# Constant products on TensorE between the router's logits, counts and totals

### What is the reference?

```python
def moe(x2d, w_router, b_router, w_gu, b_gu, w_dn, b_dn):      # x2d 264 x 1024
    logits = x2d @ w_router + b_router                         # 264 x 32
    top_vals, top_idx = lax.top_k(logits, TOP_K)               # 4 of 32
    gates = softmax(top_vals)
    # each expert e, for the tokens that chose it:
    h = xb @ w_gu[e] + b_gu[e]                                 # 1024 -> 2048
    g, up = minimum(h[:, 0::2], 7), clip(h[:, 1::2], -7, 7)
    act = (up + 1) * (g * sigmoid(1.702 * g))
    y = act @ w_dn[e] + b_dn[e]                                # 1024 -> 1024
    # out[token] += gate * y
```

### What was edited?

Four groups of products are put into TensorE's stream, 4, 4, 6 and 2 of them. Each multiplies the constant identity (128 x 128) with 256 columns of constants and writes to the second half of a bank of PSUM that no instruction reads at that time. They carry no waits and no signals.

```diff
+            def keep_running(n, bank):
+
+                for _ in range(n):
+                    pe.matmul(ps[:, bank, 256:512], ident, con[:, 0:256], start=True, stop=True)
+
             out_quarters(1).then_inc(S["outp_s"], 1)
             out_tile(0)
             quarter_rows()
...
             logits(0)
+            keep_running(4, 1)
             logits(1)
+            keep_running(4, 1)
             count_before(0)
             logits(2)
             count_before(1)
+            keep_running(6, 3)
             count_before(2)
 
             for m, j in enumerate(SEQ):
                 mm = pe.matmul(ps[:, 4, E:2 * E], cc("ones", 0, ROWS[j]), msk[0:ROWS[j], j, :],
                                start=(m == 0), stop=(m == NT - 1))
             mm.then_inc(S["posd"], 1)
+            keep_running(2, 7)
```

### What does the profiler show before the change?

The page is one execution under the profiler, slowest core; times in us unless marked ns, Lnnn a source line. Parts: engine busy times, 40 slices in busy tenths (PEclk is TensorE's granted clock), DMA queues, the critical chain, the costliest instruction groups (busy, mean ns, idle before and its releaser), DMA issues.

```text
span 1142.6 us, 13128 instructions
## 1 busy us (share of the span) xinstructions
PE 1074.8 (94%) x4810; PEld 423.4 (37%) x4810; DVE 338.3 (30%) x666; ACT 156.4 (14%) x278; POOL 17.9 (2%) x37
## 2 busy tenths in 40 slices
PE   3979888999999999999999999999999999999996
PEld 2866445333333333333333333333333323232322
DVE  2386548313131313131313131303131221213132
ACT  2317222010101010101010101010110101010100
POOL 1300000000000000000000000000000000000000
PEclk9998896899999999999999999999999999999998
DMA  9903225899999999999999999999999999999992
GB/s 347 375 14 78 91 91 218 346 409 424 422 422 424 422 422 425 424 424 424 424 424 422 424 425 423 422 425 423 424 423 424 424 423 424 424 424 422 424 422 101
DMA packets 60354, 422.11 MB, mean 369 GB/s; under 512 B 7369, under 2 KB 7593, under 8 KB 11158
## 3 DMA queue, kind: packets, MB, share of 16 engines
q1 hardware_dynamic: 58656, 418.10, 88.5%
q0 software_dynamic: 1136, 2.71, 0.7%
q10 hardware_dynamic: 534, 0.92, 0.2%
HBM read 420.43 MB, written 2.33 MB: 370 GB/s over the span
## 4 chain that ended last, share of the span: by engine, by line
PE 66%; DMA 15%; SPq 10%; DVE 4%; ACT 2%; issue 2%; ACTq 1%; DVEq 0%
PE ps L1402 25%; DMA ring<-in_w_gate_up_dram 15%; PE ps L1430 15%; SPq L255 8%; PE ps L1364 8%; PE ps L1446 4%; PE ps L1098 4%; PE ps L1259 3%; PE ps L1410 2%; PE ps L1121 2%; SPq L258 1%; PE ps L1128 1%; PE ps L1381 1%; ACT ring L486 1%; DVE regC L720 1%
## 5 line engine op out<-in xcount | busy, mean ns | idle before, releaser
L1402 PE MATMUL ps<-ring,regA 128*64 128x512 f32 x1536 | 341.5, 594 | 10.7 <-DMA ring<-in_w_gate_up_dram 10.3
L1402 PEld LDWEIGHTS ps<-ring,regA 128*64 128x64 f32 x1536 | 108.5, 137 | 236.0 <-issue 201.3
L1430 PE MATMUL ps<-ring,regA 128*64 128x512 f32 x768 | 177.4, 605 | 0.8 <-issue 0.7
L1048 DVE TENSOR_SCALAR regA<-ps 128x512 f32<-128x512 f32 x32 | 22.1, 691 | 423.8 <-PE ps L1410 423.8
L596 ACT ACTIVATE regA<-regA 128x512 f32<-128x512 f32 x32 | 20.1, 629 | 666.5 <-DVE regA L1048 666.5
L1062 DVE COPY regA<-ps 64x512 f32<-64x512 f32 x64 | 44.1, 688 | 205.5 <-PE ps L1430 204.5
L1364 PE MATMUL ps<-regA 128*128 128x512 f32 (+1 forms) x192 | 100.3, 649 | 0.0
L1430 PEld LDWEIGHTS ps<-ring,regA 128*64 128x64 f32 x768 | 53.0, 138 | 99.2 <-issue 97.4
L1446 PE MATMUL ps<-regA 128*128 128x512 f32 (+1 forms) x136 | 68.2, 626 | 0.0
L1364 PEld LDWEIGHTS ps<-regA 128*128 128x128 f32 (+1 forms) x192 | 32.3, 194 | 67.0 <-issue 67.0
L1042 DVE TENSOR_TENSOR x_row<-x_row,ps 128x512 f32<-128x512 f32 x68 | 42.3, 682 | 3.3 <-PE ps L1446 2.6
(11 more groups left out here) (276 smaller groups left out, 746.7 us busy)
## 6 DMA issues: line engine op xcount, KB each, us to landing
ring<-in_w_gate_up_dram SPq DMA_DIRECT2D x192, 1024.0 KB, 26.2
ring<-in_w_down_dram SPq DMA_DIRECT2D x96, 1024.0 KB, 26.2
hT_t<-in_w_gate_up_dram SPq DMA_DIRECT2D x16, 1024.0 KB, 26.6
regA<-in_w_gate_up_dram SPq DMA_DIRECT2D x16, 1024.0 KB, 27.0
regC<-in_w_gate_up_dram SPq DMA_DIRECT2D x16, 1024.0 KB, 27.2
regD<-in_w_gate_up_dram SPq DMA_DIRECT2D x16, 1024.0 KB, 27.6
regA<-in_w_down_dram SPq DMA_DIRECT2D x8, 1024.0 KB, 26.8
regC<-in_w_down_dram SPq DMA_DIRECT2D x8, 1024.0 KB, 27.0
```

Source lines behind the costliest of these rows:

```text
L1048: dve.tensor_scalar(g_sb, gu[:, 0::2], LIMIT, None, ALU.min).then_inc(m_g, 1)
L1402: mm = pe.matmul(ps[64 * h:64 * h + 64, 1 + n, :], xT[:, kt, 64 * odd:64 * odd + 64], w[:, 1024 * h + 512 * n:1024 * h + 512 * n + 512], s ...
L1430: mm = pe.matmul(ps[64 * n:64 * n + 64, 4, :], actT[:, j, 64 * h:64 * h + 64], w[:, 1024 * t + 512 * n:1024 * t + 512 * n + 512], start=(s ...
```

### What were the times without the change?

| | |
|---|---|
| median of 3 runs | 1144.62 us (1144.36 to 1147.15) |
| the profiled execution | 1144.44 us, span 1142.6 us |
| TensorE busy | 1074.8 us (94%), mean granted clock 0.974 |
| VectorE, ScalarE busy | 338.3 us (30%), 156.4 us (14%) |
| DMA | 422.11 MB, mean 369 GB/s |
| router's first logits to the end of the totals | 164.84 to 183.9 us |
| first expert's first product | 196.52 us |
| granted clock, 160 to 165, 165 to 170, 170 to 190 us | 1.00, 0.87, 0.50 |
| granted clock, 190 to 195, 195 to 210 us | 0.74, 1.00 |
| rate of the DMA, 185 to 190, 190 to 195, 195 to 200 us | 115, 2, 16 GB/s |

### What was predicted before the run?

The kernel was taken to hang on TensorE and VectorE in turn, later on weight transfers. Gather -5.0, counts and totals -1.8, transposes -0.8, first group +0.8, fourth +0.7 gave -6.1 us; forecast 1138.8 us, range 1136 to 1146.

### Faster or slower?

Run time stayed within half a per cent, down by 0.3%.

With the change the kernel takes 1140.67 us (median of 20 runs, 1137.02 to 1144.10), against 1144.76 us before (median of 20 runs, 1139.55 to 1147.15). The ratio is 0.997, with a 95% interval of 0.9959 to 0.9982: faster by about 0.3%. The difference of the medians is 4.1 us. Both kernels spread over about 7 us from run to run, which is more than the gain.

A forecast was written before the change was run, and what follows sets the result against it.

The forecast's parts named there:

- What brings the first expert forward brings the end forward by about as much: From first expert to end, bound by weight transfers: the end was claimed to move about as much as the first expert.
- Gather at full clock, -5.0 us: Six gather products before the first expert: 10.28 us at half clock, claimed 5.3 at full clock, so -5.0 us.
- Counts and totals at full clock, -1.8 us: Counts and totals (1.76 and 1.74 us), claimed to lose about 0.9 us each at full clock; -1.8 in the sum.
- Transposes -0.8 us: Router transposes at full clock, claimed to bring VectorE's copy about 0.8 us earlier relative to the mask.
- first group +0.8 us: First added group, claimed to delay the second tile's transposes, and with them VectorE's chain, by about 0.8 us.
- Fourth group +0.7 us: Last added group, ahead of the gather: claimed to add at most 0.9 us, entered in the sum as +0.7.
- The second and third mostly fill waits: Second and third added groups, 1.8 and 2.6 us at full clock, claimed to run mostly while TensorE waits for VectorE.
- if the clock holds: Condition on the -6.1 us sum: TensorE's granted clock stays full; the stretch of counts and totals was named as thin.
- one chance in four: Clock fall in counts and totals, claimed to return part of the gather's loss; chance about one in four.
- The way to slower: Clock falls anyway, added products cost 0.86 us each, gather pushed back some 6 us: about 1150 us; slower given 0.12.

### Why was the prediction right?

The prediction was 1138.8 us, range 1136 to 1146, 70% for faster by over 0.3%. Measured was 1140.67 us, 4.1 us less than before instead of the 6.1 us that its sum named or the 5.8 us that it forecast. Two things make the number a weak test: the range also holds the time before, 1144.76 us, and the ratio of 0.997 (0.9959 to 0.9982) lies on the line of 0.3%, so whether the gain is over 0.3% isn't settled. The mechanism is the better test.

The main cause of the gain: TensorE's granted clock, which was 0.50 ahead of and through most of the gather in the kernel before (the gather is the products that fetch the first two experts' rows). The third group, 6 products of 256 columns in TensorE's wait for the last mask, brings it back to 1.00 ahead of the gather, which then takes 5.9 us instead of 10.3. With this group alone the kernel took 1139.01 us against 1145.09 us before (ratio 0.9954, 0.9939 to 0.9968). With only the two groups of 4 it took 1145.69 against 1144.98 us (1.0007, 0.9998 to 1.0017), with the gather at 10.15 us. With the third group cut to 3 products the clock came back only in the gather (7.82 us), and the time was 1144.36 against 1145.09 us. That it is the clock, and not the order or the filled wait, is shown by the same 16 products with 2 rows in place of 128: TensorE was fully busy, the clock stayed at 0.50, the gather took 10.21 us and the kernel 1152.31 us (1.0063, 1.0048 to 1.0078).

Point by point:

- "What brings the first expert forward brings the end forward by about as much": right in the profile of the change, and only roughly in general. From the first expert's first product to the end of the span were 946.1 us before and 946.1 with it. With the products of 2 rows the first expert came 7.6 us later and the end 7.1. But in the six other kernels that were profiled the distance was 942.8 to 945.6 us, so it moves by as much as the change wins. The clock falls a second time in the first expert pair, and in the two kernels with the shortest distances (third and fourth group 942.8 us, third group alone 943.2) it was back after 6.8 us instead of the 10.2 of all others.
- Gather at full clock, -5.0 us: it was 5.73 us instead of 10.09 along the chain of instructions that wait for each other, -4.4 us. This term was 0.6 too large.
- Counts and totals at full clock, -1.8 us: 1.76 us instead of 3.31 along the same chain, -1.6 us.
- Transposes -0.8 us and first group +0.8 us: the first mask came 0.7 us later, measured from the first tile's transposes, and the last mask 0.1 us earlier (16.98 against 17.07 us). The two cancelled as said.
- Fourth group +0.7 us: 0.95 us. It wasn't needed: the third group alone kept a gather of 6.00 us.
- "The second and third mostly fill waits", in a sum given "if the clock holds": this step failed for the third group. The clock didn't hold. It fell at 178 us, after waits of 0.88 and 0.31 us, transposes, and small products (32 columns wide), and the third group took 5.49 us, not 2.6. Along the chain the counts began 19.13 us after the first transposes, not 17.12 as before, so 2.0 us were lost (2.1 behind the mask, less the 0.1 by which the mask came earlier). -4.4 - 1.6 + 1.0 + 2.0 makes -3.0 us, and the stage from the first logits to the first expert measured -2.96. The prediction did give one chance in four to a fall, but placed it behind the third group, in the counts and totals, where it would have shortened the gain in the gather.
- The way to slower (the clock falls anyway, each product costs 0.86 us, 1150 us) was sized nearly right: the products of 2 rows did that. They took up to 0.95 us each, and the kernel 1152.31 us.

Could the missing 2 us be had? Not simply. With three more products before the last logits the third group took 2.86 us and ended before the mask, but the clock fell after counts and totals instead, at 184.8 us, the fourth group and the gather took 0.7 and 1.1 us longer, and the kernel took 1141.27 us against 1144.98. And halving the third group, which ends its overrun, lost the gain in eight of twelve executions; in the other four, at a mean clock of 0.983 to 0.985, the kernel took 1140.2 to 1142.6 us.

What stays open is the rest of the size: the change's own profile shows 3.0 us in its stage and the medians 4.1 us. Its profiled execution was one of the longer ones and started the stage 2.2 us later; where the clock fell in the others wasn't seen. What is on record is the mean granted clock of each execution, and it goes with the time: the six executions of 1143 us and more had 0.978 or 0.979, the fourteen shorter ones 0.980 to 0.987. With the third group alone the gap is wider: 3.2 us in the stage, 6.1 between the medians. So a net gain of about 3 us from the clock in and ahead of the gather is shown; that the rest comes from the clock in other stretches is likely and not shown.

### What carries over to other kernels?

Look at the granted clock in the stretch ahead of the first dense products, not only at the mean: here 0.974 over the span hid a gather at half clock on the critical path. Useless products can pay where they put back the clock before dense work that the end waits for, and where most of them stands in a wait; here six products of 128 rows in the last wait did all of the work, and those placed earlier to hold the clock did none. When a trial moves the time by less than the spread between runs, compare distances between the same two instructions in the profiles as well as medians.

### What did the runs show of the hardware?

- TensorE's busy share doesn't tell whether the clock comes back. With products of 2 rows it was busy for 5.00 of every 5 us from 180 to 195 us, and the granted clock was 0.50, the lower of its two levels (1.2 of 2.4 GHz). With the same products at 128 rows it was 1.00 from 185 us. The Trainium skill, "TensorE: Matmul & The Clock Gate", Part 1, "What's actually happening", says that the ratio is set by how busy TensorE has been recently; these rows add that being busy by its instructions wasn't enough here, with products of 2 rows. The clock's second fall, in the first expert pair, fits: in the kernel before, TensorE was busy for 8.00 of 8 us from 205 to 213 us, ending with products of 2 and of 32 rows from 210.4 us on, and the clock fell to 0.50 at 213.1 us.
- Holding the clock and bringing it back weren't worth the same: keeping it from falling at 168.7 us cost 8 products and gained nothing, and a group of 6 that began at half clock at 179.25 us had it back at about 183.0 us.
- The same code upstream of the change took a different time with a different clock. In the eight profiles the first logits began at 164.8 to 165.6 us where the mean granted clock from 80 to 160 us was 0.89, at 165.8 us where it was 0.87, and at 167.0 to 167.2 us where it was 0.85. How much of the spread of about 7 us between executions comes from this isn't separated by any run here.
